# A two-layer hybrid block with a mixture of experts: token rows gathered by an indirect DMA, and the combine as two one-pass products with a one-hot matrix

**Profile.** How to read it: one execution, slowest core, us unless ns; L and a number is a source line. 1 busy time by engine, 2 the same in 40 slices (tenths; PEclk the granted TensorE clock), 3 DMA queues, 4 the chain that set the end, 5 groups by cost and what they waited for, 6 DMA issues and landing times.

```text
span 1638.9 us, 20095 instructions
## 1 busy us (share of the span) xinstructions
PE 1615.3 (99%) x7727; PEld 1327.3 (81%) x7727; DVE 1284.1 (78%) x1520; ACT 1007.3 (61%) x1307; POOL 38.8 (2%) x70
## 2 busy tenths in 40 slices
PE   9999999999999999999999999999999999999996
PEld 8887888888888787888788888787888878888775
DVE  5786887555556786887698998989898898898984
ACT  5655434544455656434577777777777777777774
POOL 3100000000000100000000000000000000000000
PEclk9999999999999999999799999999999999999999
DMA  8434435665555344445699999999999999999980
GB/s 284 152 129 154 155 129 188 194 195 181 190 187 179 132 145 149 144 145 190 226 365 351 363 352 335 350 333 362 352 335 351 328 364 345 339 354 330 353 291 26
DMA packets 291188, 410.78 MB, mean 251 GB/s; under 512 B 15842, under 2 KB 221460, under 8 KB 291092
## 3 DMA queue, kind: packets, MB, share of 16 engines
q1 hardware_dynamic: 289440, 407.69, 73.5%
q10 hardware_dynamic: 1652, 1.80, 0.3%
HBM read 408.38 MB, written 1.05 MB: 250 GB/s over the span
## 4 chain that ended last, share of the span: by engine, by line
PE 95%; DVE 3%; issue 1%; ACT 0%; DMA 0%; POOL 0%; ACTq 0%; POOLq 0%; DVEq 0%
PE ps L1378 28%; PE ps L1380 28%; PE ps L1379 27%; PE ps L1600 2%; PE ps L1771 1%; PE ps L1777 1%; PE ps L1473 1%; PE ps L1758 1%; PE ps L1435 1%; PE ps L1757 1%; DVE wlo L863 1%; PE ps L1483 1%; DVE arena L1128 0%; PE ps L1578 0%; DVE arena L1123 0%
## 5 line engine op out<-in xcount | busy, mean ns | idle before, releaser
L863 DVE TENSOR_TENSOR wlo<-arena,whi 128x1024 fp32r<-128x1024 f32 x774 | 911.7, 1221 | 152.9 <-ACT whi L517 137.6
L517 ACT ACTIVATE whi<-arena 128x1024 fp32r<-128x1024 f32 x774 | 773.5, 1052 | 156.7 <-PE ps L1380 148.8
L1378 PE MATMUL ps<-whi,ahi 128*128 128x512 f32 (+1 forms) x2040 | 818.9, 401 | 1.0 <-issue 1.0
L1380 PE MATMUL ps<-wlo,ahi 128*128 128x512 f32 (+1 forms) x2040 | 796.6, 390 | 0.0
L1379 PE MATMUL ps<-whi,alo 128*128 128x512 f32 (+1 forms) x2040 | 795.1, 390 | 0.0
L1378 PEld LDWEIGHTS ps<-whi,ahi 128*128 128x128 f32 x2040 | 383.9, 188 | 82.6 <-issue 6.9
L1380 PEld LDWEIGHTS ps<-wlo,ahi 128*128 128x128 f32 x2040 | 383.3, 188 | 81.4
L1379 PEld LDWEIGHTS ps<-whi,alo 128*128 128x128 f32 x2040 | 384.4, 188 | 77.6 <-issue 4.1
L863 DVE TENSOR_TENSOR alo<-ps,ahi 128x256 fp32r<-128x256 f32 (+3 forms) x135 | 69.9, 521 | 54.8 <-ACT ahi L517 40.2
L647 ACT ACTIVATE ahi<-ps 128x256 fp32r<-128x256 f32 x88 | 33.8, 384 | 101.7 <-PE ps L1777 101.7
L517 ACT ACTIVATE ahi<-ps 128x512 fp32r<-128x512 f32 (+2 forms) x47 | 28.2, 609 | 68.5 <-PE ps L1698 29.5
(11 more groups left out here) (206 smaller groups left out, 840.8 us busy)
## 6 DMA issues: line engine op xcount, KB each, us to landing
arena<-in_moe_wg SPq DMA_DIRECT2D x176, 512.0 KB, 5.2
arena<-in_moe_wu SPq DMA_DIRECT2D x176, 512.0 KB, 6.8
arena<-in_moe_wd SPq DMA_DIRECT2D x176, 512.0 KB, 6.1
arena<-in_w_in SPq DMA_DIRECT2D x112, 512.0 KB, 4.5
arena<-in_w_branch SPq DMA_DIRECT2D x24, 512.0 KB, 4.2
arena<-in_dense_wg SPq DMA_DIRECT2D x22, 512.0 KB, 4.0
arena<-in_dense_wu SPq DMA_DIRECT2D x22, 512.0 KB, 5.0
arena<-in_dense_wd SPq DMA_DIRECT2D x22, 512.0 KB, 4.2
```

The costliest lines, as they stand in the source:

```text
L517: return nc.scalar.activation(dst, src, ACT.Copy)
L863: return V.tensor_tensor(dst, src, hi.bitcast(f32), ALU.subtract)
L1378: TE.matmul(o, ahi[:, sa], whi[:, sw], start=start, stop=False)
L1380: return TE.matmul(o, ahi[:, sa], wlo[:, sw], start=False, stop=stop)
```

**Starting point.**

| what | value |
|---|---|
| measured time, median of 3 (lowest to highest) | 1638.92 us (1637.47 to 1639.09) |
| the profiled execution's own time, and its span | 1640.61 us, 1638.9 us |
| busy over the span: PE, PEld, DVE, ACT, POOL | 99%, 81%, 78%, 61%, 2% |
| mean granted clock of TensorE | 0.992 |
| chain that ended last | PE 95%, DVE 3%, issue 1% |
| DMA queue q1 | 407.69 MB, 73.5% |
| split of half a granule, VectorE (L863, 128x1024) | 1221 ns |
| split of half a granule, ScalarE (L517, 128x1024) | 1052 ns |
| 900 to 1500 us (six experts): waits of the weight queue for the split of an older granule (L402 on L863) | 413.8 us, 198 times |
| 900 to 1500 us: waits of TensorE | none listed |
| median landing time of 512 KB, expert weights: gate, up, down | 5.2, 6.8, 6.1 us |

**Task.**

```python
SEQ, D_MODEL, N_EXPERTS, D_FF_EXPERT = 256, 1024, 8, 2816

def swiglu(v, wg, wu, wd):
    return (jax.nn.silu(v @ wg) * (v @ wu)) @ wd

def moe_swiglu(v, router, wg, wu, wd):
    logits = (v @ router).astype(F32)
    top_val, top_idx = lax.top_k(logits, TOP_K_EXPERTS)          # 2 of 8
    top_w = jax.nn.softmax(top_val, axis=-1)
    combine = jnp.sum(jax.nn.one_hot(top_idx, N_EXPERTS, dtype=F32) * top_w[..., None], axis=-2)
    y = jnp.zeros_like(v)
    for e in range(N_EXPERTS):
        y = y + combine[..., e:e + 1] * swiglu(v, wg[e], wu[e], wd[e])
    return y
```

**Patch.**

1. ScalarE writes the normed rows of v as float32 (`v_nat`), and GpSimd's queue stores them to an HBM buffer once (1 MB).
2. For experts 1 to 7 TensorE multiplies the one-hot `psel` (float32) with a column of token numbers (`tokens_of_slots`), VectorE copies the 128 numbers out, and GpSimd's queue gathers the 128 rows of 4 KB with an indirect DMA. TensorE then only transposes the rows (`turn_rows`, 8 transposes). Expert 0 is gathered as before.
3. The placement matrix for the combine is the transposed one-hot itself, in fp32r; VectorE no longer builds the weighted copy (two operations less for an expert). The output Y is split into `y_hi` (ScalarE, in place of the copy) and `y_lo` (VectorE, new), and the combine is `y_hi` and `y_lo` times that matrix, one pass each. The router weight is the scalar of VectorE's addition to h.

```diff
+            def gather_rows():
+                for t in range(NT):
+                    pool.wait_ge(v_nat, t + 1)
+                    pool.dma_start(v_dram[t * P:(t + 1) * P, :], u_nat(t)).then_inc(v_stored, 16)
+                pool.wait_ge(v_stored, 16 * NT)
+                for e in range(1, NE):
+                    pool.wait_ge(slots_ready, e)
+                    pool.wait_ge(gathered, 2 * e)
+                    pool.indirect_dma_start(out=wk(XN, D), out_offset=None, in_=v_dram[:, :],
+                                            in_offset=bass.IndirectOffsetOnAxis(ap=token_of[:, e:e + 1], axis=0))\
+                        .then_inc(tokens_landed, 16)
...
                     # ScalarE
+                            if e == 0 and k == 2:
+                                act.wait_ge(v_lo, NT)
+                                for t in range(NT):
+                                    nc.scalar.activation(u_nat(t), u_nat(t), ACT.Copy, scale=rstd(4, t)).then_inc(v_nat, 1)
-                                    copy(wk(Y, 1024), bank(2, 1024)).then_inc(m_y, 1)
+                                    copy(y_hi, bank(2, 1024)).then_inc(m_y, 1)
...
                     # VectorE
+                    def add_weighted(e, t, view, psum_view):
+                        return V.scalar_tensor_tensor(out=view, in0=psum_view, scalar=col(COMB + 16 * t, e), in1=view,
+                                                      op0=ALU.mult, op1=ALU.add)
+
+                    def y_lo(ready, o, n):
+                        dve.wait_ge(m_y, ready)
+                        lo_of(y_lo_[:, o:o + n], bank(2 + o // 512, n), y_hi[:, o:o + n]).then_inc(m_ylo, 1)
...
+                            if k == 1 and e > 0:
+                                y_lo(e, 0, 1024)
...
+                            if kind == "down" and j == 3 and e + 1 < NE:
+                                dve.wait_ge(slots_done, e + 1)
+                                V.tensor_copy(token_of[:, e + 1:e + 2], bank(5, 1, SEQ)).then_inc(slots_ready, 1)
...
+                    for half in range(2):
+                        y_lo(NE + half, 512 * half, 512)
                     for half in range(2):
                         dve.wait_ge(last_combined, half + 1)
-                        add_to_h(h_half_of(half), bank(6 if half == 0 else 0, 1024).rearrange("p (t f) -> p t f", t=NT))\
-                            .then_inc(comb_added, 1)
+                        for t in range(NT):
+                            last = add_weighted(NE - 1, t, h[:, t * D + half * 512:t * D + half * 512 + 512],
+                                                bank((6 if half == 0 else 0) + t))
+                        last.then_inc(comb_added, 1)
...
                     # TensorE
+                    def tokens_of_slots():
+                        for t in range(NT):
+                            last = TE.matmul(bank(5, 1, SEQ), psel[:, t * P:(t + 1) * P].bitcast(f32), token_ids[:, t:t + 1],
+                                             start=t == 0, stop=t == NT - 1)
+                        last.then_inc(slots_done, 1)
+
+                    def turn_rows(half):
+                        for c in range(4):
+                            last = TE.transpose(bank(6 + half, P, c * P), wk(XN + (4 * half + c) * P, P), ident[:, :])
+                        last.then_inc(gathered, 1)
...
-                    def combine(q, t, done=combined):
+                    def combine_half(q, t, half, o):
+                        place, f = place_t[:, q * 256 + t * P:q * 256 + t * P + P], slice(half * 512, half * 512 + 512)
+                        TE.matmul(o, place, y_hi[:, f], start=True, stop=False)
+                        return TE.matmul(o, place, y_lo_[:, f], start=False, stop=True)
...
                             if j == 0 and e > 0:
                                 pe.wait_ge(m_y, e)
+                                pe.wait_ge(m_ylo, e)
...
+                            if j == 2 and e + 1 < NE:
+                                pe.wait_ge(onehot, 2 * e + 4)
+                                pe.wait_ge(ct_out, e + 1)
+                                tokens_of_slots()
...
                             if j in (8, 9) and e + 1 < NE:
                                 if j == 8:
                                     pe.wait_ge(comb_added, 2 * e)
-                                gather(j - 8, onehot, 4 * e + 8, gathered)
+                                pe.wait_ge(tokens_landed, 16 * (e + 1))
+                                turn_rows(j - 8)
```

More of the change, by code:

```diff
@@ L91, in build @@
         biggest = sb("biggest", 1, i32)
+        token_of = sb("token_of_slot", NE, u32)
+        token_ids = sb("token_ids", NT)
+        v_dram = nc.dram_tensor("v_rows", (SEQ, D), f32).ap()
         ps = ctx.enter_context(nc.psum_tensor("ps", [P, 8 * 512], f32))
@@ L176, in build @@
         v_hi, v_lo, vt_act, vt_dve = sem("v_hi"), sem("v_lo"), sem("vT_act"), sem("vT_dve")
+        v_nat, v_stored, slots_done, slots_ready = (sem("v_natural"), sem("v_stored"), sem("slots_done"),
+                                                    sem("slots_ready"))
+        tokens_landed, token_ids_ready = sem("tokens_landed"), sem("token_ids_ready")
         router_done, gap, gap_exp = sem("router_done"), sem("gap"), sem("gap_exp")
@@ L184, in build @@
                                             sem("moe_ffT_hi"), sem("moe_ffT_lo"))
-        m_y, combined, comb_added = sem("moe_y"), sem("combined"), sem("comb_added")
+        m_y, m_ylo, combined, comb_added = sem("moe_y"), sem("moe_y_lo"), sem("combined"), sem("comb_added")
         stored = sem("stored")
@@ L311, in build @@
         SIL, FFN_, CPN, CSB, Y = T + 256, T + 512, T + 768, T + 1024, T + 1536
+        y_hi, y_lo_, place_t = ahi[:, 0:D], alo[:, 0:D], ahi[:, D:D + 512]
         VT = T + 3072
+        XN = T + 4096
         XG, FFT = 2048, 4096
@@ L450, in _ @@
                       allow_small_or_imprecise_dtypes=True).then_inc(pool_consts, 1)
+            pool.iota(token_ids[:, :], [[P, NT]], base=0, channel_multiplier=1,
+                      allow_small_or_imprecise_dtypes=True).then_inc(token_ids_ready, 1)
             def build_masks():
@@ L509, in _ @@
                 norm(3 * layer + 1)
+                if layer == 1:
+                    gather_rows()
                 norm(3 * layer + 2)
@@ L780, in comb_out @@
                         act.wait_ge(ct_done, value)
-                        copy(wk(CSB + q * 256, 256), bank(5, 256)).then_inc(ct_out, 1)
+                        copy(place_t[:, q * 256:q * 256 + 256], bank(5, 256)).then_inc(ct_out, 1)
                     for half in range(2):
@@ L807, in _ @@
                                         act.wait_ge(*((down_half, 2) if half == 0 else (gemm_done, n + 1)))
-                                        copy(wk(Y + half * 512, 512), bank(2 + half)).then_inc(m_y, 1)
+                                        copy(y_hi[:, half * 512:half * 512 + 512], bank(2 + half)).then_inc(m_y, 1)
                             convert(n + WR)
@@ L1240, in _, with place_tokens @@
                     link(V.tensor_copy(by_tile(POS, 8, 16), bank(1, 16).rearrange("p (t k) -> p t k", k=8)))
-                    def place_tokens(e, done):
+                    def place_tokens(e, done, weighted=False):
                         for t in range(NT):
@@ L1246, in place_tokens @@
                                             col(SEL + 16 * t, e), ALU.is_equal, ALU.mult).then_inc(done, 1)
-                        for t in range(NT):
+                        for t in range(NT if weighted else 0):
                             V.tensor_scalar(wk(CPN + t * P, P), slots_iota[:, :], col(POS + 16 * t, e),
@@ L1262, in ffT_lo, with add_combined @@
                         lo_of(alo[:, o], bank(4, 256), ahi[:, o]).then_inc(m_tlo, 1)
-                    def add_combined(t, value):
-                        dve.wait_ge(combined, value)
-                        add_to_h(h[:, t * D:(t + 1) * D], bank(6, 1024)).then_inc(comb_added, 1)
+                    def add_combined(e, t):
+                        dve.wait_ge(combined, 2 * e + t + 1)
+                        return add_weighted(e, t, h[:, t * D:(t + 1) * D], bank(6, 1024)).then_inc(comb_added, 1)
+                    def add_weighted(e, t, view, psum_view):
[4 more added lines that the diff above has]
+                        lo_of(y_lo_[:, o:o + n], bank(2 + o // 512, n), y_hi[:, o:o + n]).then_inc(m_ylo, 1)
                     place_tokens(0, onehot)
@@ L1287, in _ @@
                             if kind == "down" and j == 1 and e + 1 < NE:
-                                dve.wait_ge(gathered, 2 * e + 2)
+                                if e == 0:
+                                    dve.wait_ge(gathered, 2)
                                 dve.wait_ge(ct_done, e + 1)
                                 place_tokens(e + 1, onehot)
+                            if kind == "down" and j == 3 and e + 1 < NE:
```

(46 more changed lines are left out.)

**Effect.** Run time went down by 0.89%.

The changed kernel takes 1624.59 us (1623.28 to 1626.21), the kernel before 1639.01 us beside it: a ratio of 0.9911, 95% interval 0.9899 to 0.9923, or 14.4 us less. The change is faster by 0.9%, which is about half of the 27 us that were forecast, and the time lies just above the range of 1604 to 1624.

A forecast was written before the change was run, and what follows sets the result against it. The prediction took TensorE to set the pace in the expert stage, busy 99.96 of 100 us. Its terms, 18.5 + 15 - 4 - 2.5 = 27 us saved, gave 1612 us, range 1604 to 1624.

The forecast's parts named there:

- the gather: Experts 1 to 7 on TensorE: eight transposes in place of 32 matmuls save 2.6 us each, 18.5 us in all.
- The token numbers: Added on TensorE: four short float32 passes, at most 0.16 us each, 0.6 us in seven experts, 4 us.
- The gathered rows: The indirect DMA has five slices of some 9 us each to land and should not be waited for.
- The combine: Eight float32 passes of 0.47 us, 3.75 together, become eight one-pass products, 1.85; saves 1.9 us in eight experts, 15 us.
- the allowance for waits: VectorE has little room within the slices, and the tail gets a split and two additions: 2 to 3 us for both.
- the strongest way to a slower kernel: Weight stream can give no more; gathered rows add about 1.5 us in seven experts, about 1649 us; unlikely, slower 0.06.

**Why the prediction was right about the work and wrong about the waits.**

**The main cause: work left TensorE's order as forecast, but half of its price came back as waits for VectorE.** The kernel became 14.4 us faster and not 27, because some 29 us of work left TensorE and 13.6 us of waits took its place. The change took 3.87 us for an expert from TensorE's order, but the distance from expert to expert, from the first transposition of one expert's hidden slices to that of the next, fell only from 100.29 to 97.55 us. The larger part of that difference is one wait, behind the second half of the gathered rows: TensorE needs the low part of the last hidden slice, and VectorE makes it behind the split of a weight granule (2.36 us). In the old kernel the second half of the gather, 1.74 us of products, ran meanwhile; now there are 0.44 us of transpositions. With the slice's low part moved ahead of that split, and nothing added or removed, the distance fell by 0.83 us to 96.72, and the time from 1624.6 to 1617.4 us, the last expert's wait included, which the change did not bring. The trace of the old kernel had the sign of it: in the last expert, where no gather was left to cover the chain, TensorE already waited 0.97 us at this place.

**The removed work was forecast well.** For the gather 2.6 us less for an expert were forecast; 16 products took 1.79 us and four transpositions take 0.44, which is 2.7 for both halves, 19 us in seven experts. The token numbers cost 0.45 us for an expert, against 0.6 forecast, 3.2 us in seven. The gathered rows land 7.7 to 9.2 us after the issue, and TensorE never waits for them, as forecast.

**The combine was mis-sized.** The forecast took 0.47 us for a float32 pass, busy time divided by the number of records, and so 15 us in all. From start to start such a record takes 0.43 us; the recorded duration of the last one in a group reaches past the start of the next product. Measured, the combine falls from 3.44 to 1.82 us for an expert: 1.62, or 13 us in eight. A float32 product of 512 columns thus takes two records of 0.43 us, 0.86 us, against 0.227 for a one-pass product: 3.8 times. The Trainium skill, in "FP8 and Floating Point Precision", section "TensorE Precision Notes", says that true FP32 goes through the array in four passes; the ratio of 3.8 in this trace is close to that.

**The step that failed is the allowance for waits.** The forecast saw that VectorE had little room within the slices and that the tail got a split more, and took 2 to 3 us for both together. It did not ask what the removed products had covered. The runs and traces show three costs:

| wait | cost | shown by |
|---|---|---|
| last slice's low part behind the split of a granule | 0.83 us an expert, 5.8 us in seven | moving that one operation: 97.55 to 96.72 us from expert to expert |
| the product of the next expert's first slice behind the new split of the output | 0.30 us an expert, 2.1 us in seven | leaving that split out: 97.25 us from expert to expert |
| the last expert's combine, and the clock behind it | 12.04 us in place of 7.98, though the combine itself is 1.6 shorter: 5.7 us | moving the last split of the output ahead of the split of a granule: 8.36 us, so 3.7 of the 5.7 |

Together 13.6 us where 2.5 were allowed. The sum of the measured terms is 19 + 13 - 3.2 - 13.6 = 15.2 us, and the kernel became 14.4 us faster. The trace places the other 0.8 us ahead of the second expert. The first transposition of the first expert starts 0.3 us later than before (805.25 against 804.94); with the whole stream it lies between 803.1 and 805.3 in the variants of the changed kernel, so that is within the scatter. And in the first expert TensorE loses 0.4 us once: behind the product at 816.42 the next starts at 816.94, 0.1 us after VectorE ends a slice's low part. ScalarE writes the rows for the store shortly before (2.19 us at 806.10) and may have delayed that chain, but no run tried it. Of the tail, 2.0 us stay open: with the split moved ahead, the combine still starts 0.5 us late and TensorE waits 2.36 us for the additions where it was 1.43 before, and no run tried those.

**Too much work on VectorE was not the reason.** Its busy time rose from 89 to 93 of 100 us, and that looked like it. But with the low parts of the gathered rows left out, 1.36 us for an expert, of which one half stood ahead of the wait, the time was 1624.0 us and the distance 97.48 us; and with one operation moved and no work taken away the wait was gone. An average share says how much an engine has to do, not what stands ahead of the operation that another engine waits for.

**It was not the stream of weights.** The forecast named it as the strongest way to a slower kernel, at 346 GB/s and a DMA share of 1.01. The stream went on to 363 GB/s. With half the bytes of the weights left out, so at 184 GB/s, the distance was 97.48 us and the time 1623.3 us.

**The tail also cost clock.** After a wait of 4.72 us on TensorE the granted clock was 0.54 for the next 5 us, near the lower of its levels (1.2 of 2.4 GHz), and products started 0.43 us apart in place of 0.23: eleven of them from 1579.8 to 1584.6 took 4.8 us where 2.5 are usual. With the wait cut to 0.36 us the clock stayed at 1.00. The Trainium skill, in "TensorE: Matmul & The Clock Gate", section "HAM oscillation — how this bites in real kernels", tells of waits between stretches of matmuls after which the next ones start at the slow clock; the trace agrees.

The gather alone, with the combine as before, took 1629.6 us, so 9.9 us of the gain are the gather's, and the combine adds some 5. The same wait stood behind the rows in that kernel, so it is not the combine that brought it; the wait of 4.72 us in the tail was not there, so that one the combine brought.

**What to carry to other kernels.**

Before work is taken from the engine that sets the pace, look at what the other engines do beneath it: work that is itself a cost may cover a chain of another engine, and only the part longer than that chain is gained. Follow the operand that this engine needs next, and see what stands ahead of it in the other engine's fixed order; moving one small operation ahead of a long one that is not urgent can be worth more than taking work from that engine: here it gave 7.2 us, where leaving 1.36 us of work an expert out gave nothing that stands clear of the spread. The cost of a pipelined instruction is read from start to start, not from busy time divided by count.

**What was unexpected of the hardware.**

The engine profile names a wait of TensorE for a semaphore of an operation that had ended shortly before as "issue" (in the changed kernel 0.54 us at 1475.29); the operation that ended it was found in VectorE's timeline, 0.1 us earlier. A DMA share of 1.01 to 1.08 of 16 engines is no sign of a full stream here: halving the bytes of the weights took it to 0.58 and left the time where it was (1623.3 us against 1624.6, within the spread of the runs). An indirect gather of 128 rows of 4 KB landed 7.7 to 9.2 us after its issue, beside weights at 363 GB/s:

```profile
L496 POOL DMA_INDIRECT arena<-v_rows,token_of_slot x7: 932/937/2024, 841.7 to 1425.6; - x7
...
DMA to landing us min/median/max: 7.7/8.1/9.2
```
